# Seven block products in place of eight in the MLP up-projection of a fp32 decoder step

## The chip, the cores and the metric
One NeuronCore of a Trainium2 chip. The metric is the device time of one execution in microseconds; the kernel before takes 1240.2 us (median of three runs, 1237.94 to 1240.45).

## The reference
One inference step of a trunk with two layers and d_model 1024, for a prompt of 512 tokens and 8 x 4 sample tokens that share all weights (544 token columns in all). Each layer has a token mixer (sliding-window attention, then a short gated convolution) beside a memory cross-attention, an output projection, and an MLP. What the change touches is the MLP:

```python
x = x + o @ p["w_out"][i]
hm = _rms_norm(x, p["norm_mlp"][i])
x = x + jnp.square(jax.nn.relu(hm @ p["w_up"][i])) @ p["w_down"][i]
```

`w_up` is 1024 x 4096 and `w_down` 4096 x 1024, all in fp32.

## The kernel before
Activations are kept transposed, [128 partitions, 8 feature blocks, 544 tokens]; the residual is `X` (`x_res` in the profile). Every fp32 product is made from parts in the reduced type fp32r: an operand is split into `hi` (a copy rounded to fp32r, made by ScalarE) and `lo` (what is left, made by VectorE), and hi*hi, hi*lo and lo*hi are added in PSUM.

Weights come in duos of 256 output columns (1 MB each) through a stage buffer with two halves, `stage[:, d]`; a quad is two duos. SyncE (`weights`, L369) loads a duo as soon as the lo part of the one before it in the same half has been made (`w_los`). ScalarE makes `w_hi` (`split_hi`, L974), VectorE `w_lo` (`split_lo`, L702, the subtraction L705).

`panel` (L403) makes one block of 128 output features for all tokens: 8 blocks of the inner dimension x 3 parts x 2 halves of 272 tokens, 48 matmuls at L419, into one of two PSUM slots `zps` (two banks each). VectorE takes the slot (`z_free`).

The MLP of a layer (`mlp`, L621) runs over four groups of 1024 hidden features. A group (`mlp_group`, L612) has an up stage of 8 panels over `act_hl[1 - l]` and a down stage of 8 panels over `act_hl[l]`: 384 matmuls each. In the up stage VectorE takes relu times `rstd` (L836), ScalarE squares it (L1077) and makes the hi part (L972), VectorE the lo part (`hidden_lo`, L825). In the down stage VectorE adds the panel to `X` (`residual`, L753).

Ahead of the MLP `out_proj` (L605) has 8 panels. After each, VectorE adds it to `X`, ScalarE makes the hi part of gain times `X` (`norm_hi`), VectorE the lo part (`norm_lo`, L745), and GpSimd adds up the squares (`sum_squares`, L1213, instructions L1221 to L1224). During the first up panel a sum over partitions (`colsum`), a root (L989) and a reciprocal (L722) give `rstd`.

Each engine runs its own instruction list in the order written, and they meet only in semaphores. The order of the work is the order of the lists.

## Time and profile before

| | us |
|---|---|
| median of three runs | 1240.2 |
| the profiled execution, its own time | 1238.45 |
| its span, first to last instruction | 1236.7 |
| TensorE busy in matmuls | 1203.8 (97%) |
| VectorE / ScalarE / GpSimd busy | 595.4 / 396.8 / 216.3 |
| mean granted TensorE clock | 0.990 of full |

The profile is of one execution. Busy times are sums of instruction durations of an engine; a matmul's end is modelled, and matmuls overlap, so the pace of TensorE is read from the starts of its matmuls and from the chain of waits, not from its busy share. "PEld" is TensorE's weight load. A line of the chain names the engine, the output tile and the source line that were on the path.

### The profile page before, as it was taken

What the parts mean: (1) busy time and instruction counts of PE and PEld (TensorE: products, weight loads), DVE (VectorE), ACT (ScalarE), POOL (GpSimd) and SP (SyncE); (2) the same over time, 40 slices, a digit from 0 to 9 for tenths busy, and PEclk for the clock granted to TensorE, in tenths of its full rate; (3) what the DMA queues carried; (4) which work ended last, traced back from release to release, by engine and by line L of the source; (5) the groups of instructions that cost most, each with busy time, mean ns of one, the idle gap of its engine ahead of it and who ended that gap; (6) DMA issues with size and microseconds to landing.
All of it is one profiled execution on the core that took longest, in us unless ns stands there. A gap on an engine that the chain in (4) does not pass through costs nothing.

```text
span 1236.7 us, 21836 instructions
## 1 busy us (share of the span) xinstructions
PE 1203.8 (97%) x9436; PEld 1164.1 (94%) x9436; DVE 595.4 (48%) x749; ACT 396.8 (32%) x578; POOL 216.3 (17%) x198
## 2 busy tenths in 40 slices
PE   4899899999999999999999999999999999999998
PEld 4899656999999999999999999999999999999998
DVE  7899765454333423424456645655342432333331
ACT  7332676324213213313332223323321421321320
POOL 7736644330000000000041212242000000000000
PEclk9999889999999999999999999999999999999999
DMA  7433431322222222221222322221222222122221
GB/s 276 164 107 114 140 116 56 137 103 68 103 75 97 97 75 92 77 102 68 102 75 96 137 69 69 70 103 68 103 79 93 75 98 102 68 102 77 93 95 45
DMA packets 22853, 120.16 MB, mean 97 GB/s; under 512 B 2676, under 2 KB 6644, under 8 KB 9732
## 3 DMA queue, kind: packets, MB, share of 16 engines
q1 hardware_dynamic: 17892, 100.93, 23.5%
q0 software_dynamic: 1632, 10.54, 2.3%
q10 hardware_dynamic: 3264, 7.74, 1.8%
q8 instruction: 50, 0.82, 0.3%
q14 instruction: 15, 0.12, 0.0%
HBM read 111.29 MB, written 5.69 MB: 95 GB/s over the span
## 4 chain that ended last, share of the span: by engine, by line
PE 87%; DVE 8%; POOL 1%; DMA 1%; issue 1%; ACT 1%; ACTq 0%; DVEq 0%; POOLq 0%
PE zps L419 80%; DVE tmp L730 2%; DVE w_lo L705 2%; PE tps L528 2%; PE ops L556 1%; PE ops L588 1%; PE zps L483 1%; DVE act_lo L858 1%; POOL sm L1246 1%; DVE act_lo L745 1%; DMA tmp<-z 1%; DVE z L715 0%; PE ops L572 0%; DVE rstd L722 0%; DVE sm L777 0%
## 5 line engine op out<-in xcount | busy, mean ns | idle before, releaser
L419 PE MATMUL zps<-act_hi,w_hi 128*128 128x272 f32 (+1 forms) x2880 | 608.0, 290 | 2.5 <-DVE w_lo L870 2.2
L419 PE MATMUL zps<-act_hi,w_lo 128*128 128x272 f32 (+1 forms) x2880 | 601.9, 289 | 0.0
L419 PE MATMUL zps<-act_lo,w_hi 128*128 128x272 f32 (+1 forms) x2880 | 600.2, 288 | 0.0
L419 PEld LDWEIGHTS zps<-act_hi,w_hi 128*128 128x128 f32 x2880 | 457.0, 189 | 7.5 <-DVE w_lo L870 2.9
L419 PEld LDWEIGHTS zps<-act_lo,w_hi 128*128 128x128 f32 x2880 | 456.3, 189 | 0.1
L419 PEld LDWEIGHTS zps<-act_hi,w_lo 128*128 128x128 f32 x2880 | 453.3, 189 | 0.0
L705 DVE TENSOR_TENSOR w_lo<-w_stage,w_hi 128x2048 fp32r<-128x2048 f32 x91 | 216.6, 2380 | 127.4 <-ACT w_hi L972 127.3
L972 ACT ACTIVATE w_hi<-w_stage 128x2048 fp32r<-128x2048 f32 (+1 forms) x93 | 175.5, 1888 | 277.1 <-PE zps L419 249.4
L753 DVE TENSOR_TENSOR x_res<-zps,x_res 128x544 f32<-128x544 f32 x80 | 57.9, 724 | 227.1 <-PE zps L419 226.3
L1077 ACT ACTIVATE tmp<-tmp 128x544 f32<-128x544 f32 x64 | 42.3, 661 | 246.9 <-DVE tmp L836 246.9
L836 DVE SCALAR_TENSOR_TENSOR tmp<-zps,rstd 128x544 f32<-128x544 f32 x64 | 46.2, 722 | 152.4 <-PE zps L419 152.4
L1246 POOL TENSOR_SCALAR sm<-sm,st 128x256 f32<-128x256 f32 (+2 forms) x55 | 54.5, 1003 | 117.1 <-DVE st L784 117.0
L1221 POOL TENSOR_TENSOR pacc<-x_res 128x544 f32<-128x544 f32 x4 | 4.9, 1214 | 363.4 <-DVE x_res L753 363.4
L972 ACT ACTIVATE act_hi<-x_res,con 128x544 fp32r<-128x544 f32 x32 | 23.9, 747 | 103.3 <-DVE x_res L753 103.3
L730 DVE RECIPROCAL tmp<-tmp 128x544 f32<-128x544 f32 (+1 forms) x16 | 49.5, 3097 | 8.0 <-ACT tmp L989 8.0
L1015 ACT ACTIVATE sm<-sm,st 128x257 f32<-128x257 f32 (+3 forms) x88 | 42.0, 480 | 29.4 <-DVE st L777 29.3
L1224 POOL TENSOR_TENSOR pacc<-pacc,psq 128x544 f32<-128x544 f32 x28 | 50.2, 1793 | 2.2
L825 DVE TENSOR_TENSOR act_lo<-tmp,act_hi 128x544 fp32r<-128x544 f32 x64 | 45.9, 717 | 6.3 <-ACT act_hi L972 6.3
L1223 POOL TENSOR_TENSOR psq<-x_res 128x544 f32<-128x544 f32 x28 | 33.8, 1208 | 69.8 <-DVE x_res L753 69.3
L972 ACT ACTIVATE act_hi<-tmp 128x544 fp32r<-128x544 f32 x64 | 42.2, 659 | 2.0
L745 DVE SCALAR_TENSOR_TENSOR act_lo<-x_res,con,act_hi 128x544 fp32r<-128x544 f32 x32 | 32.4, 1012 | 21.3 <-ACT act_hi L972 21.3
L972 ACT ACTIVATE pt<-tps 128x512 f32<-128x512 f32 (+1 forms) x41 | 22.4, 559 | 37.1 <-PE tps L528 37.0
(116 smaller groups left out, 530.2 us busy)
## 6 DMA issues: line engine op xcount, KB each, us to landing
w_stage<-wst SPq DMA_DIRECT2D x92, 1024.0 KB, 4.9
kx<-xkT POOLq DMA_DIRECT2D x4, 1024.0 KB, 5.3
vx<-xv POOLq DMA_DIRECT2D x4, 1024.0 KB, 7.0
x_res<-xT ACTq DMA_DIRECT2D x1, 2176.0 KB, 11.0
tmp<-z ACTq DMA_DIRECT2D x32, 68.0 KB, 2.0
yT<-x_res ACTq DMA_DIRECT2D x8, 272.0 KB, 2.0
memx<-memT SPq DMA_DIRECT2D x2, 512.0 KB, 4.7
vb<-swav POOLq DMA_DIRECT2D x1, 1024.0 KB, 7.5
```

What stands on the lines that cost most here:

```text
L419: mm = pe.matmul(zps[slot][:, h, 0:n], w_[:, d, k, w:w + 128], r_[:, k, c0 + h * n:c0 + (h + 1) * n], start=(j == 0 and i == 0), stop=(j = ...
L705: dve.tensor_tensor(w_lo[:, d], stage[:, d], w_hi[:, d].bitcast(f32), ALU.subtract).then_inc(w_los[d], 1)
L730: link(dve.reciprocal(tmp[:, 3, 0:cols], tmp[:, 2, 0:cols]))
L745: dve.scalar_tensor_tensor(out=lo[:, k, :], in0=X[:, k, :], scalar=gain(norm, k), in1=hi[:, k, :].bitcast(f32), op0=ALU.mult, op1=ALU.subt ...
L753: dve.tensor_tensor(halves(X[:, m, :]), zp(p % 2), halves(X[:, m, :]), ALU.add).then_inc(z_free[p % 2], 1)
L825: dve.tensor_tensor(lo[:, m, :], tmp[:, 3 + m % 2, :], hi[:, m, :].bitcast(f32), ALU.subtract).then_inc(u_lo, 1)
L836: dve.scalar_tensor_tensor(out=halves(tmp[:, m % 2, :]), in0=zp(m % 2), scalar=0.0, in1=halves(rstd[:, :]), op0=ALU.max, op1=ALU.mult).the ...
L972: return act.activation(out, in_, ACT.Copy, **kw)
L1015: ins = act.activation(sm[b][:, u, 0:w], sm[b][:, u, 0:w], ACT.Exp, bias=st[:, b, 0, u:u + 1], scale=-1.0, accum_out=st[:, b, 1, u:u + 1])
L1077: act.activation(tmp[:, 3 + m % 2, :], tmp[:, m % 2, :], ACT.Square).then_inc(u_sq, 1)
L1224: ins = pool.tensor_tensor(pacc[:, 0:cols], pacc[:, 0:cols], psq[:, 0:cols], ALU.add)
L1246: ins = pool.tensor_scalar(sm[at][:, u, 0:w], sm[at][:, u, 0:w], st[:, at, 2, u:u + 1], None, ALU.mult)
```

## The change
The up stage of a group is made as a block product with seven multiplications in place of eight (the Winograd form of Strassen's scheme). The tokens are cut into two halves of 272, the inner dimension into pairs of neighbouring 128-blocks (four pairs, index `a`), and the 256 outputs of a duo into two blocks. Per duo there are seven `product`s of 4 pairs x 3 parts = 12 matmuls of 128x128x272, 84 in place of 96; the count of matmuls of a group falls from 768 to 720.

The products need sums of blocks:

- On the weight side four sums per duo, 128 x 512 each. GpSimd makes S1 and S2 (`sums_12`, two dependent additions), VectorE S3 and S4 (`sums_34`). The hi and lo parts are then made of S1 and S2 together, of S3 and S4 together, of A12 and A22 together (128 x 1024 each) and of A11 (128 x 512); 3584 columns per duo where there were 2048.
- On the activation side seven forms per pair, made once per layer in `out_proj`: per pair five operations of 128 x 272 on VectorE, five hi parts on ScalarE and five lo parts on VectorE.
- On the output side partial sums of products are copied out of PSUM by ScalarE (`copy_t1`, `copy_u5`, `copy_u2`, 128 x 272 each), while later products go on accumulating in the same bank, and VectorE adds them (`take_c11`, `take_c12`, `take_c22`).

`rstd` no longer stands in the up stage: since the relu is squared, 1/mean-square is applied to the output of the down stage (`scaled_residual`, a multiplication and an addition of 128 x 544 where there was one addition). The root on ScalarE falls away; `colsum` moves behind the up stage of the first group, and VectorE makes the scaled mean and the reciprocal (`mean_square`) ahead of the first residual of the down stage. Relu becomes ScalarE's. The cross-attention keys of layer 1 are loaded by GpSimd later (up to the last group of layer 0).

The order on TensorE for a duo n (a group has four) is as follows; the first group of a layer waits in addition for the forms.

```diff
-                for m in range(8):
-                    panel(q + m // 4, m % 4, *act_hl[1 - l], ready=first if m == 0 else None)
-                    if m == 0 and stat:
-                        colsum(stat, NT)
...
+                product_1(q, l, u0, 0, fresh)
+                for n in range(4):
+                    u, new = u0 + n, fresh and n == 0
+                    product_5(q, l, u, n, new)
+                    product_6(l, u, n, new)
+                    if n < 3:
+                        product_1(q, l, u + 1, n + 1, False)
+                        product_7(l, u, n, new)
+                        product_2(q, l, u, n, new, early)
+                    else:
+                        product_2(q, l, u, n, new, early)
+                        product_7(l, u, n, new)
+                    product_3(l, u, n, new)
+                    product_4(l, u, n, new)
+                if stat:
+                    colsum(stat, NT)
```

What each product waits for (`u` counts duos):

```diff
+            def product_1(q, l, u, n, fresh):
+                pe.wait_ge(w_lo_a11, u + 1)
...
+            def product_5(q, l, u, n, fresh):
+                pe.wait_ge(w_lo_s12, u + 1)
...
+            def product_6(l, u, n, fresh):
+                pe.wait_ge(t1_out, u + 1)
...
+            def product_2(q, l, u, n, fresh, early):
+                pe.wait_ge(w_los[n % 2], q + (n // 2 + 1))
...
+            def product_7(l, u, n, fresh):
+                pe.wait_ge(w_lo_s34, u + 1)
+                pe.wait_ge(u2_out, u + 1)
...
+            def product_3(l, u, n, fresh):
+                pe.wait_ge(u5_out, u + 1)
...
+            def product_4(l, u, n, fresh):
+                pe.wait_ge(c22_out, u + 1)
```

ScalarE's list in the up stage:

```diff
+                for n in range(4):
+                    u = u0 + n
+                    if n == 0:
+                        copy_t1(u, 0, early)
+                    hi_s34(q, u, n)
+                    if n:
+                        squared_1(q, u - 1, u0 * 2 + 2 * (n - 1), n - 1, early)
+                        relu_21(q, u0 * 2 + 2 * (n - 1), n - 1, early)
+                    hi_a12_a22(q, u, n)
+                    if n == 0:
+                        hi_a11(q, u + 1, 1)
+                    else:
+                        hidden_1_hi(l, u - 1, n - 1)
+                    copy_u5(u, n, early)
+                    copy_u2(q, u, n)
+                    if n < 3:
+                        hi_s12(q, u + 1, n + 1)
+                    else:
...
+                        copy(w_hi[:, 0], stage[:, 0]).then_inc(w_his[0], 1)
+                    if n:
+                        square_21(q, u - 1, n - 1)
+                        hidden_2_hi(q, l, u - 1, n - 1)
+                    if n < 3:
+                        copy_t1(u + 1, n + 1, early)
+                    if n < 2:
+                        hi_a11(q, u + 2, n + 2)
```

VectorE's list in the up stage, and the sums on both engines:

```diff
+                for n in range(4):
+                    u = u0 + n
+                    lo_s34(u)
+                    lo_a12_a22(q, n)
+                    if n == 0:
+                        lo_a11(u + 1, 1)
+                    else:
+                        hidden_lo(l, u0 * 2 + 2 * (n - 1), 2 * (n - 1))
+                    if n < 3:
+                        lo_s12(u + 1)
+                    else:
+                        split_lo(q + 2, 0)
+                    if n:
+                        hidden_lo(l, u0 * 2 + 2 * (n - 1) + 1, 2 * (n - 1) + 1)
+                    take_c22(u, n)
+                    if n < 3:
+                        sums_34(u + 1, n + 1)
+                    take_c11(u, n)
+                    if n < 2:
+                        lo_a11(u + 2, n + 2)
+                    take_c12(q, u, n)
...
+            def sums_34(u, n):
+                d = n % 2
+                dve.wait_ge(w_sum12, u + 1)
+                dve.tensor_tensor(wsum[:, 2], w_block(d, 0, 0), w_block(d, 1, 0), ALU.add)
+                dve.tensor_tensor(wsum[:, 3], wsum[:, 1], w_block(d, 0, 1), ALU.add).then_inc(w_sum34, 1)
...
+            def sums_12(q, u, n):
+                d = n % 2
+                pool.wait_ge(w_in[d], (q + n // 2) * 16 + 16)
...
+                pool.tensor_tensor(wsum[:, 0], w_block(d, 1, 0), w_block(d, 1, 1), ALU.add).then_inc(w_sum1, 1)
+                pool.wait_ge(w_sum1, u + 1)
+                pool.tensor_tensor(wsum[:, 1], wsum[:, 0], w_block(d, 0, 0), ALU.add).then_inc(w_sum12, 1)
```

VectorE's list in the last panels of `out_proj`, with the forms (ScalarE's list has `hi_s12` and `hi_a11` at m = 6 and the hi parts of the forms behind each panel; GpSimd has `sums_12` at m = 6 between its squares):

```diff
+                    elif m == 6:
+                        lo_s12(u0)
+                        lo_a11(u0, 0)
+                        sums_34(u0, 0)
                     residual(q0, m)
                     taken(dve, q0 + m // 4, m % 4)
-                    norm_lo(n, m, norm)
+                    a = m // 2
+                    if m % 2 == 0:
+                        raw_even(l, norm, a)
+                        form_lo(l, norm, a, 1)
+                        form_lo(l, norm, a, 2)
+                    else:
+                        raw_odd(l, norm, a)
+                        for step in (3, 4, 5):
+                            form_lo(l, norm, a, step)
```

## Rows read from the trace of the kernel before
**Rows 1.** The page: TensorE's busy time, and the chain's shares by engine.
```profile
PE 1203.8 (97%) x9436; PEld 1164.1 (94%) x9436; DVE 595.4 (48%) x749; ACT 396.8 (32%) x578; POOL 216.3 (17%) x198
...
PE 87%; DVE 8%; POOL 1%; DMA 1%; issue 1%; ACT 1%; ACTq 0%; DVEq 0%; POOLq 0%
```
**Rows 2.** The chain in order of time (start, length, what), MLP of layer 0.
```profile
274.32 384.86 PE zps L419 x3072
```
**Rows 3.** Busy time by stretch: one looped group, up and down.
```profile
370.70:466.90 96.20, 96.20 (x770) 96.20 (x769) 34.72 (x33) 25.44 (x24) 0.00 (x0) 1.00 0.26 88
```
**Rows 4.** Groups of instructions by shape: count, busy us, mean ns, idle before.
```profile
L705 DVE TENSOR_TENSOR w_lo<-w_stage,w_hi 128x2048 fp32r<-128x2048 f32 x91 | 216.6, 2380 | 127.4 <-ACT w_hi L972 127.3
L972 ACT ACTIVATE w_hi<-w_stage 128x2048 fp32r<-128x2048 f32 x91 | 173.5, 1907 | 277.1 <-PE zps L419 249.4 <-DVE x_res L753 19.4 <-issue 8.3
...
L836 DVE SCALAR_TENSOR_TENSOR tmp<-zps,rstd 128x544 f32<-128x544 f32 x64 | 46.2, 722 | 152.4 <-PE zps L419 152.4
...
L722 DVE RECIPROCAL rstd<-tmp 128x544 f32<-128x544 f32 x4 | 14.2, 3554 | 6.6 <-ACT tmp L989 6.6
...
L989 ACT ACT_TABLE_LOAD x3 | 3.8, 1283 | 0.1
...
L717 DVE TENSOR_TENSOR tmp<-zps,rstd 128x256 f32<-128x256 f32 x8 | 3.3, 414 | 0.0
...
L972 ACT ACTIVATE w_hi<-w_stage 128x1024 fp32r<-128x1024 f32 x2 | 2.0, 1039 | 0.0
```
**Rows 5.** Timeline (start, us, engine line), TensorE: first matmuls of an up panel.
```profile
273.95 0.61 PE L419 MATMUL zps<-act_hi,w_hi 128*128 128x272 f32 x2
```
**Rows 6.** Timeline, VectorE, at the end of that panel and in a looped group.
```profile
280.37 0.72 DVE L836 SCALAR_TENSOR_TENSOR tmp<-zps,rstd 128x544 f32<-128x544 f32 x1 [0.88 <-PE zps L419]
...
376.59 0.72 DVE L836 SCALAR_TENSOR_TENSOR tmp<-zps,rstd 128x544 f32<-128x544 f32 x1 [5.19 <-PE zps L419]
377.23 0.71 DVE L825 TENSOR_TENSOR act_lo<-tmp,act_hi 128x544 fp32r<-128x544 f32 x1
380.53 2.29 DVE L705 TENSOR_TENSOR w_lo<-w_stage,w_hi 128x2048 fp32r<-128x2048 f32 x1 [2.59 <-ACT w_hi L972]
```
**Rows 7.** Timeline, ScalarE, the same looped group.
```profile
377.34 0.66 ACT L1077 ACTIVATE tmp<-tmp 128x544 f32<-128x544 f32 x1 [4.49 <-DVE tmp L836]
378.04 0.66 ACT L972 ACTIVATE act_hi<-tmp 128x544 fp32r<-128x544 f32 x1
378.60 1.90 ACT L972 ACTIVATE w_hi<-w_stage 128x2048 fp32r<-128x2048 f32 x1
```
**Rows 8.** Weight loads by SyncE (L373): from issue to landing.
```profile
DMA to landing us min/median/max: 4.8/4.9/6.6
```
**Rows 9.** Timeline, GpSimd: an addition of 128x544 by itself and one beside VectorE.
```profile
28.11 1.35 POOL L1224 TENSOR_TENSOR pacc<-pacc,psq 128x544 f32<-128x544 f32 x1
...
30.77 3.28 POOL L1224 TENSOR_TENSOR pacc<-pacc,psq 128x544 f32<-128x544 f32 x1
```
**Rows 10.** Timeline, VectorE, beside the second of them.
```profile
29.66 3.17 DVE L705 TENSOR_TENSOR w_lo<-w_stage,w_hi 128x2048 fp32r<-128x2048 f32 x1
```
**Rows 11.** Timeline, VectorE, the last residual of the first output projection.
```profile
267.43 0.72 DVE L753 TENSOR_TENSOR x_res<-zps,x_res 128x544 f32<-128x544 f32 x1 [3.47 <-PE zps L419]
```
**Rows 12.** Timeline, GpSimd, squares of that block (ends at 271.20).
```profile
269.47 1.73 POOL L1224 TENSOR_TENSOR pacc<-pacc,psq 128x544 f32<-128x544 f32 x1
```
**Rows 13.** Timeline, TensorE: the first matmul behind a short gap and behind a longer one.
```profile
33.23 0.44 PE L454 MATMUL ops<-con,tmp 128*128 128x128 f32 x2 [1.39 <-DVE tmp L717]
...
39.31 0.66 PE L454 MATMUL ops<-con,tmp 128*128 128x128 f32 x2 [2.78 <-DVE memv L739]
```
**Rows 14.** Stretches of TensorE: busy us (count), granted clock, DMA share, GB/s.
```profile
32.30:35.70 3.40, 2.47 (x21) 1.00 0.44 120
...
39.10:42.50 3.40, 3.19 (x15) 0.50 0.00 0
```

More of the change, by code:

```diff
@@ L854, in memory_lo @@
+                g = GROUPS - 1
+                mlp_group(q0 + 4 * g, l, 16 * l + 4 * g, 32 * l + 8 * g, then=then, more=False)
             def memory_lo(k):
@@ new lines, in out_proj @@
+            def out_proj(q0, l, norm):
+                for m in range(8):
+                    if m < 6:
+                        split_next(q0 + m // 4, m % 4)
+                    else:
+                        if m == 6:
+                            hi_s12(q0 + 2, 16 * l, 0)
+                            hi_a11(q0 + 2, 16 * l, 0)
+                    taken(act, q0 + m // 4, m % 4)
+                    for step in ((1, 2), (3, 4, 5))[m % 2]:
+                        form_hi(l, norm, m // 2, step)
@@ new lines, in copy_t1, with copy_u5, copy_u2 @@
+            def copy_t1(u, n, early):
+                if not early or n >= 2:
+                    act.wait_ge(c11_out, u - 1)
+                act.wait_ge(prod[1], u + 1)
+                copy(t1_buf(n), bank_b(n)).then_inc(t1_out, 1)
+            def copy_u5(u, n, early):
+                if not early or n >= 1:
+                    act.wait_ge(c22_out, u)
+                act.wait_ge(prod[5], u + 1)
+                copy(u5_buf, bank_c(n)).then_inc(u5_out, 1)
+            def copy_u2(q, u, n):
+                if n >= 2:
+                    act.wait_ge(z_free[0], q * 2 + (n - 1))
+                else:
+                    act.wait_ge(z_free[0], q * 2)
+                act.wait_ge(prod[6], u + 1)
+                copy(u2_buf(n), bank_b(n)).then_inc(u2_out, 1)
@@ new lines, in squared_1, with hidden_1_hi @@
+            def squared_1(q, u, h, n, early):
+                if not early or n >= 1:
+                    act.wait_ge(u_lo, h - 1)
+                act.wait_ge(z_free[0], q * 2 + (n + 1))
+                act.activation(tmp[:, 3, :], tmp[:, 0, :], ACT.Relu).then_inc(u_relu, 1)
+                act.wait_ge(u_relu, u + 1)
+                act.activation(tmp[:, 3, :], tmp[:, 3, :], ACT.Square).then_inc(u_sq, 1)
+            def hidden_1_hi(l, u, n):
+                act.wait_ge(u_sq, u + 1)
+                copy(act_hl[l][0][:, 2 * n, :], tmp[:, 3, :]).then_inc(u_hi, 1)
```

336 lines of the change are left out of this document (274 added, 62 removed).

## The prediction
> **What bounds the kernel now.** I began with the page's busy times and the shares of the chain [rows 1]: TensorE has 97% of the span and 87% of the chain. The chain in order of time [rows 2] then shows the MLP of layer 0 as one piece: 3072 matmuls in 384.86 us with nothing between them, so 0.1253 us each and 6.01 us for a panel of 48. The reader is to see that no other engine appears in that piece. The stretch of one looped group [rows 3] says the same from the other side: 96.2 us, in which VectorE is busy for 34.7 and ScalarE for 25.4. So TensorE's count of matmuls is the time of the MLP, and VectorE and ScalarE have room, but only as long as none of their results is late. The groups by shape [rows 4] give the prices of the conversions and the timelines [rows 5 to 7] the prices of a hand-over.
>
> **What is removed.** 48 of 768 matmuls per group, eight groups (two layers): 48 x 0.1253 = 6.0 us a group, 48.1 us in all. The new matmuls have the old shape (128x128x272) and the old parts, so I keep the pace. If nothing else moved: 1238.45 - 48.1 = 1190. All below is about how much of this comes through.
>
> **Prices of an instruction and a hand-over.** ScalarE: 1.90 for 2048 columns, 1.04 for 1024, 0.66 for 544 [rows 4, 7]; on that line 0.6 for 512 and 0.42 for 272. VectorE: 2.29 for 2048, 0.72 for 544, 0.41 for 256 [rows 4, 6], so 1.22 for 1024, 0.69 for 512, 0.43 for 272. Behind an unrelated instruction the next starts some 0.08 us before the one ahead ends (376.59 + 0.72 against 377.23) on VectorE and 0.10 (378.04 + 0.66 against 378.60) on ScalarE; behind one that it depends on, 0.03 after it (377.34 + 0.66 against 378.04) [rows 6, 7]. From TensorE to VectorE: the panel that starts at 273.95 has its slots filled by 280.06 (48 x 0.1253, and 0.1 for its slow first pair), its reader starts at 280.37, so 0.3 [rows 5, 6]. From VectorE back to TensorE the same 0.1 for the first pair and as much for the wait: 0.2. A weight duo lands 4.9 us after its issue [rows 8]; with 0.2 for SyncE, 5.1 after its half of the stage is free.
>
> **The up stage of an ordinary group.** A product of 12 matmuls is 1.50 us, a duo 10.5, the stage 336 x 0.1253 = 42.1 against 48.1 before. I walk the three lists by hand from t = 0, the end of the last down panel.
>
> *Start.* S1, S2 and A11 were converted during panel 6 and 7, so products 1 and 5 run to 3.0. ScalarE's first entry is copy_t1, which waits for product 1 (1.8 to 2.2); only behind it come S3/S4 (to 3.1), A12/A22 (to 4.1) and A11 of the next duo (to 4.6). VectorE follows: 4.4, 5.5, 6.1. Product 6 ends at 4.5, and product 1 of duo 1, which needs that last lo part, starts at 6.3: TensorE stands for 1.8 us.
> *Duo 0 to 2.* Then products 7, 2, 3, 4 are in step up to 13.8. What could be late is u2 before product 7 (ready 17.7, wanted 18.3 in duo 1; 28.2 against 28.8 in duo 2), A11 of the duo after next (its duo lands at 10.6, its lo part is ready at 12.7, wanted 16.8; 23.8 against 27.3), and c22 (20.7 against 22.8). No stall, but margins of 0.6.
> *Duo 3.* Product 2 needs A12/A22, which ScalarE reaches behind S3/S4 (33.6 to 34.7), two activations of 544 and one of 272: hi at 37.2, lo at 38.4, product 2 at 38.6 instead of 37.8 (0.8 late). c22 stands on VectorE behind split_lo of the down duo (1.90 on ScalarE from 38.4, 2.29 on VectorE to 42.6) and a hidden_lo: ready at 43.6 where product 4 wants it at 43.1, 0.7 late. The stage ends at 45.3. The lo part of the last hidden block comes at about 48.9, wanted in the first down panel after 42 matmuls, at 50.6: covered.
> Every list has more waits per instruction than before, with values worked out in the loop. Rows of before show this only where an instruction of 0.66 us covers it (377.34 to 378.04, no added time [rows 7]); with instructions of 0.4 the cover is thinner. Below: nothing. Above: a tenth on each of some 17 ScalarE instructions of a duo would eat its room. I take 0.6 us a group, near the lower end, since the row nearest to it shows none. So 45.9 against 48.1: 2.2 us a group, 17 us in eight.
>
> VectorE has about 8.9 us of work a duo (three of 1.22, two of 0.72, three of 0.69, four of 0.43) and ScalarE 8.5 (three of 1.04, four of 0.66, five of 0.42, one of 0.6) in a window of 10.5 to 11.4: this is tight, and a rival below rests on it.
>
> **GpSimd's two sums beside VectorE.** Alone, an addition of 544 took 1.35 us; beside VectorE's subtraction of 2048 it took 3.28, and that subtraction 3.17 instead of 2.29 [rows 4, 9, 10]. So the pair of sums of 512 is worth 2.6 to 6.2 us, of a duo's 10.5. S1/S2 of duo 2 can start at 11.8 (behind w_sum34) and are wanted by ScalarE at 17.4; those of duo 3 start at 22.5 and are wanted at 28.0: covered up to 5.5 us, which is most of that range. VectorE loses up to 38% on what lies beside them, some 0.9 us a duo, in a place where its results are 2 to 3 us early. I take nothing here for an ordinary group. The Trainium skill, GPSIMD Engine Reference, section Specifications, says that GpSimd shares its SBUF interfaces with VectorE and that they contend where VectorE has two SBUF inputs. The trace agrees (3.17 against 2.29 on such a subtraction); by the rule every lo part and weight sum of VectorE would be exposed while GpSimd works, and none of the additions that read PSUM.
>
> **The start of a layer (twice).** t = 0 is the end of the last out_proj panel. Before, TensorE went on without a gap, since the first up panel takes the blocks one by one. After panel 5 (-12.0) its residual ends at -11.0; GpSimd needs 3.0 for its squares (compare 268.15, end of a residual, with 271.20 [rows 11, 12]) and then 2.7 to 3.4 for S1/S2: -5.2. ScalarE and VectorE convert S1/S2 and A11 to -2.3, VectorE sums S3/S4 to -1.1, and only then takes panel 6 (ready at -5.7). Its forms end at 1.5, panel 7 is taken at 2.1, D7, D6, T4 to 3.4; ScalarE makes hi parts to 5.2 and only then copy_t1 (5.5). Product 6 starts at 5.7 instead of 3.0 (2.7 us), and product 1 of duo 1 waits for S3/S4, A12/A22 and A11 behind the lo parts of the forms (VectorE to 6.5, then 7.7, 8.9, 9.5): 9.7, another 2.5. Against the ordinary group the stage ends 3.4 us later; with GpSimd's squares and sums lying beside those VectorE instructions 0.4 more: 3.8 a layer, 7.6 in two. mean_square costs VectorE 0.7 + 3.55 [rows 4] behind the last hidden_lo: 49.6 + 3.8 to 57.7; split_lo and the residual then free slot 0 at 61.4, wanted by panel 2 at 62.6 (45.9 + 3.8, 0.9 for colsum, two panels): just covered. The root on ScalarE that goes, with its table load of 1.28, was hidden [rows 2, 4]. The second VectorE instruction of each residual is hidden in panels of 6.01 except at the very end: +0.7 once. The moved key load has some 40 us ahead of its reader: nothing.
>
> **The clock.** Behind a gap of 2.78 us the granted clock was 0.50 (1.2 of 2.4 GHz) in the stretch from 39.1 to 42.5, and 15 matmuls ran in it where 28 do at full clock; behind a gap of 1.39 it stayed at 1.00 [rows 13, 14]. So one fall costs about 1.6 us. The gap of 1.8 in an ordinary group lies nearer to the one that did nothing, the gaps of 2.7 and 2.5 near the one that did. I take one fall among the four gaps at the layers' starts and an even chance of one more anywhere: 1.5 x 1.6, so 2.5 us.
>
> **Sum**, against the profiled execution's own 1238.45: -17 + 7.6 + 0.7 + 2.5 = -6, so 1232. It lies 1.75 under the median of the runs (1240.2), less than the terms are sure of; I leave it at 1232 (factor 0.993).
>
> **Rivals.**
> *A, the hand-overs hold better (0.15).* If copy_t1 and the late c22 cost half of what I walk, and no clock falls: 4.1 us a group won, 32.8, less 8.3 + 2: 1238.45 - 22.5 = 1216. For: many instructions start before the one ahead has ended. Against: the first stall is a plain order in ScalarE's list.
> *B, ScalarE and VectorE set the pace of the up stage (0.24, slower).* The place is duo 1 to 3; it decides from the point where the work of a duo with its waits passes 10.5 us on either engine. ScalarE: 8.5 and a tenth for each of its 17 waits is 10.2; at 0.2 it is 11.9. VectorE: 8.9 and 0.9 beside GpSimd is 9.8. At 11.5 a duo the stage is 1.8 + 4 x 11.5 + 1.5 = 49.3, 1.2 more than before: 8 x 1.2 + 8.3 + 2.5 = +20, 1259. For: margins of 0.6 us, and in-order lists in which one late result delays all behind it. Against: dependent instructions in the loop followed each other in 0.03 us.
> *C, the clock falls in each ordinary group too (0.08).* Six more at 1.6: 1232 + 9 = 1241, no change.
> *D, a table load between Relu and Square (0.02).* One load is 1.28 us [rows 4]; with two changes a duo ScalarE has 2.6 us more, 11.1 at least, and with four 13.6: from 1255 up to over 1330. Against: in before Copy and Square alternate with no load. The Trainium skill, ScalarE: Activation LUTs, section on table sets, says that relu and copy are in every set; no run here has shown Relu, and by that rule nothing would be loaded.
> *E, the start of a layer costs twice what I walk (0.06)*, by the queue behind residual 6: 1240.
>
> **How the numbers follow.** The forecast (0.45) has its own range of 1224 to 1239: a stall more or less of 0.8 us a group and a clock fall or two. What a measurement can tell from no change is 0.2%, 2.5 us. Faster: nearly all of the forecast and A, 0.60. Same: C, E and the upper edge of the forecast, 0.15. Slower: B, D and what is left of them, 0.25. The range of 8 in 10 reaches from inside A to inside B: 1214 to 1256.
>
> **What would show it.** Right: 5760 matmuls in the MLPs at 0.125 us while they run; a gap of about 2 us on TensorE 4.5 us into each up stage, ended by VectorE's lo part of A11; small ones before product 2 and product 4 of the fourth duo; two gaps of 2.5 to 3 at each layer's start, the first ended by copy_t1; no gap in the down stages. Wrong: gaps in every duo before product 7 or 2 (B), clock under 1.00 in the middle groups (C), table loads between L419's stretches (D), a pace above 0.125 inside a product.

## The result

The changed kernel takes 1251.1 us (median of 4 runs, 1250.2 to 1251.9) where the kernel before took 1240.3 beside it: a ratio of 1.0089, 95% interval 1.0071 to 1.0107. It is slower by 0.9%. The forecast was 1232 us, "faster". The profiled execution took 1251.88 us, its span is 1250.1.

Below, "before" is the kernel before and "after" the changed kernel. The page of the changed kernel (engines: busy us, share of the span, instructions; then the chain's shares), to stand beside [rows 1]:

```profile
PE 1181.8 (95%) x9052; PEld 1130.1 (90%) x9052; DVE 828.8 (66%) x1103; ACT 501.5 (40%) x855; POOL 305.0 (24%) x262
...
PE 59%; DVE 19%; ACT 8%; issue 7%; DMA 4%; POOL 3%; ACTq 0%; DVEq 0%; SPq 0%; POOLq 0%
```

The 384 matmuls are gone (9436 - 9052), but TensorE is no longer 87% of the chain: VectorE has 19%. The next question is where. Stretches of the changed kernel (length, then busy us and count for PE, PEld, DVE, ACT, POOL; granted clock, DMA share, GB/s). The first is a looped group from down stage to down stage and answers [rows 3]; the second runs from the start of the output projection of layer 0 to the first down stage of the MLP; the other three lie in and after the output projections:

```profile
423.00:517.10 94.10, 91.52 (x722) 90.67 (x722) 57.50 (x68) 37.73 (x57) 11.00 (x8) 1.00 0.26 91
220.50:328.70 108.20, 97.91 (x725) 95.79 (x726) 84.85 (x99) 46.41 (x74) 31.88 (x23) 0.94 0.22 76
...
272.80:279.60 6.80, 5.56 (x23) 4.92 (x22) 6.51 (x8) 0.48 (x2) 4.63 (x4) 0.51 0.00 0
283.00:289.80 6.80, 4.62 (x21) 4.29 (x21) 4.83 (x6) 3.00 (x5) 0.00 (x0) 0.51 0.36 119
860.00:877.00 17.00, 11.58 (x48) 10.94 (x49) 12.36 (x14) 7.06 (x13) 6.16 (x5) 0.51 0.18 62
```

and the kernel before over the same work as the second of them:

```profile
219.00:316.30 97.30, 97.30 (x775) 97.13 (x774) 45.56 (x39) 32.28 (x33) 20.79 (x15) 1.00 0.30 107
```

Two things are to be read here. An ordinary group takes 94.1 where it took 96.2. The start of a layer (output projection and first up stage) takes 108.05 us by the first matmuls of its stages (220.36 to 328.41), in layer 1 109.1 (805.78 to 914.87); before, it took 97.2. The balance closes: two starts are 10.9 and 11.9 longer, six ordinary groups 2.0 shorter each (94.2 on the mean), together +10.8, and the medians differ by 10.8.

The timeline of TensorE of the changed kernel (start, us, engine, line, operation, tiles; in brackets the idle time before and who ended it) shows the gaps of the first up stage, and last the one that begins 4.5 us into an ordinary up stage:

```profile
272.40 0.84 PE L678 MATMUL zps<-xf,wf 128*128 128x272 f32 x3 [2.83 <-issue]
...
275.65 1.27 PE L678 MATMUL zps<-xf,wf 128*128 128x272 f32 x4 [1.05 <-DVE xf L999]
...
282.08 0.90 PE L678 MATMUL zps<-xf,wf 128*128 128x272 f32 x5 [2.66 <-ACT tmp L1222]
...
286.75 1.05 PE L678 MATMUL zps<-xf,wf 128*128 128x272 f32 x3 [2.19 <-DVE wf L851]
...
477.04 0.64 PE L678 MATMUL zps<-xf,wf 128*128 128x272 f32 x3 [1.41 <-DVE wf L851]
```

The first gap, 3.0 us, stands ahead of product 1 of duo 0. The profile names no releaser for it ("issue"), but by the kernel product 1 waits for the PSUM slot of panel 6, and residual 6, which frees it, ends at 272.30 (its row is below), 0.1 ahead of the first matmul. The second lies inside product 1 and is ended by the forms of block 6; the third stands ahead of product 6 (`copy_t1`), the fourth ahead of product 1 of duo 1 (lo part of A11).

Start to start, less the pace of 0.125, the gaps of the first duos of layer 0 are 3.0, 1.4, 3.0 and 2.5 us, and 0.7 in the output projection: 10.6. In layer 1 they are 3.0, 2.0, 3.0, 1.9 and 0.8: 10.7. Beside them 92 matmuls (23 + 21 + 48) ran in the stretches at half clock: at 0.125 more each that is up to 5.5 us in layer 0 and 6.0 in layer 1. With the two small gaps of duo 3 (1.2) this makes up to 17.3 and 17.9 over the bare 91.2 us (97.2 less 48 matmuls); measured are 16.9 and 17.9.

VectorE, the changed kernel, in the output projection and at the end of it:

```profile
233.47 0.50 DVE L982 SCALAR_TENSOR_TENSOR tmp<-x_res,con,tmp 128x272 f32<-128x272 f32 x1
234.01 1.22 DVE L985 SCALAR_TENSOR_TENSOR tmp<-x_res,con,tmp 128x272 f32<-128x272 f32 x1
235.32 1.41 DVE L987 SCALAR_TENSOR_TENSOR tmp<-x_res,con,tmp 128x272 f32<-128x272 f32 x1
...
242.50 0.72 DVE L902 TENSOR_TENSOR x_res<-zps,x_res 128x544 f32<-128x544 f32 x1
...
256.43 0.72 DVE L902 TENSOR_TENSOR x_res<-zps,x_res 128x544 f32<-128x544 f32 x1
...
271.58 0.72 DVE L902 TENSOR_TENSOR x_res<-zps,x_res 128x544 f32<-128x544 f32 x1
272.33 1.29 DVE L976 TENSOR_SCALAR tmp<-x_res,con 128x272 f32<-128x272 f32 x1
273.66 1.52 DVE L977 SCALAR_TENSOR_TENSOR tmp<-x_res,con,tmp 128x272 f32<-128x272 f32 x1
```

and GpSimd at the same times:

```profile
233.58 1.34 POOL L1633 TENSOR_TENSOR psq<-x_res 128x544 f32<-128x544 f32 x1 [4.81 <-DVE x_res L902]
235.00 1.43 POOL L1634 TENSOR_TENSOR pacc<-pacc,psq 128x544 f32<-128x544 f32 x1
...
272.38 1.09 POOL L1633 TENSOR_TENSOR psq<-x_res 128x544 f32<-128x544 f32 x1 [4.87 <-DVE x_res L902]
273.55 1.34 POOL L1634 TENSOR_TENSOR pacc<-pacc,psq 128x544 f32<-128x544 f32 x1
```

An operation of 0.50 us (L982) takes 1.22 and 1.41 (L985, L987, the same form) when an instruction of GpSimd has just begun, and ends 0.3 us after that one does. Such lengths look like a turn waited for and not like a shared rate; the experiments test it. With several such turns per pair of blocks, the residuals of blocks 2 and 4 lie 13.9 us apart (242.50, 256.43) where TensorE makes two panels in 12.0. VectorE falls behind and reaches block 6 at 271.58, 2 us after the last panel.

### The profile page after: what moved, and what is told of

It is laid out like the page before. It is cut to its first block, busy times and chain, and to the rows that moved or that the text cites. A ratio compares the mean times of both kernels' runs of the same rounds, so it can differ in the third digit from the quotient of the medians.

```text
span 1250.1 us, 22258 instructions
## 1 busy us (share of the span) xinstructions
PE 1181.8 (95%) x9052; PEld 1130.1 (90%) x9052; DVE 828.8 (66%) x1103; ACT 501.5 (40%) x855; POOL 305.0 (24%) x262
## 4 chain that ended last, share of the span: by engine, by line
PE 59%; DVE 19%; ACT 8%; issue 7%; DMA 4%; POOL 3%; ACTq 0%; DVEq 0%; SPq 0%; POOLq 0%
PE zps L478 44%; PE zps L678 7%; DMA w_stage<-wst 3%; ACT wf L1222 3%; DVE tmp L879 2%; DVE wf L858 2%; DVE w_lo L829 2%; PE tps L587 2%; PE ops L615 1%; DVE wf L851 1%; ACT w_hi L1222 1%; ACT tmp L1397 1%; PE zps L542 1%; PE ops L647 1%; PE ops L678 1%
## 5 line engine op out<-in xcount | busy, mean ns | idle before, releaser
L478 PE MATMUL zps<-act_hi,w_hi 128*128 128x272 f32 (+1 forms) x1856 | 396.7, 292 | 3.7 <-DVE w_lo L1120 2.2
L478 PE MATMUL zps<-act_hi,w_lo 128*128 128x272 f32 (+1 forms) x1856 | 390.5, 289 | 0.0
L478 PE MATMUL zps<-act_lo,w_hi 128*128 128x272 f32 (+1 forms) x1856 | 389.6, 289 | 0.0
L678 PE MATMUL zps<-xf,wf 128*128 128x272 f32 x2304 | 313.9, 296 | 32.4 <-DVE wf L851 12.3
L678 PEld LDWEIGHTS zps<-xf,wf 128*128 128x128 f32 x2304 | 303.1, 194 | 39.5 <-DVE wf L851 14.3
L478 PEld LDWEIGHTS zps<-act_hi,w_hi 128*128 128x128 f32 x1856 | 296.4, 189 | 9.1 <-DVE w_lo L1120 2.9
L478 PEld LDWEIGHTS zps<-act_lo,w_hi 128*128 128x128 f32 x1856 | 295.8, 190 | 0.1
L478 PEld LDWEIGHTS zps<-act_hi,w_lo 128*128 128x128 f32 x1856 | 294.0, 190 | 0.0
L829 DVE TENSOR_TENSOR w_lo<-w_stage,w_hi 128x2048 fp32r<-128x2048 f32 x59 | 141.0, 2389 | 47.1 <-ACT w_hi L1222 46.8
L1222 ACT ACTIVATE wf<-w_sum 128x1024 fp32r<-128x1024 f32 x64 | 67.7, 1058 | 98.0 <-PE zps L478 60.4
```

Of the source, the lines that this page charges most:

```text
L478: mm = pe.matmul(zps[slot][:, h, 0:n], w_[:, d, k, w:w + 128], r_[:, k, c0 + h * n:c0 + (h + 1) * n], start=(j == 0 and i == 0), stop=(j = ...
L678: mm = pe.matmul(bank, wf_hl[pw][:, fw, a, :], x_form(l, px, fx, a)[:, 0, :], start=(begin and a == 0 and j == 0), stop=(a == KC // 2 - 1 ...
L829: dve.tensor_tensor(w_lo[:, d], stage[:, d], w_hi[:, d].bitcast(f32), ALU.subtract).then_inc(w_los[d], 1)
L1222: return act.activation(out, in_, ACT.Copy, **kw)
```

## The experiments

Two explanations stood at the outset, beside two narrower ones that the expectations call R1 (only the place of S1/S2 behind the squares is to blame) and R2 (the forms are simply that much work for VectorE). *Lock* (L): two-tensor instructions of GpSimd keep VectorE's instructions out for their whole length, and that makes the start of a layer long. *Order:* the lists of ScalarE and VectorE put the wrong thing first at the start. Each version is given by its ratio to the kernel before in the same session, and by the length of the two starts (97.2 before, 108.05 and 109.1 after) and the mean of the six ordinary groups (96.2 before, 94.2 after).

**No squares at the start** (`s_no_squares`): GpSimd leaves out its squares of blocks 0 to 6, only block 7 is squared, so the mean square is not the right one.

```diff
                     x = src[:, k, 0:cols]
+                    if n in (3, 5):
+                        if k == KC - 1:
+                            ins = pool.tensor_tensor(pacc[:, 0:cols], x, x, ALU.mult)
+                        continue
```

> The changed kernel without seven of the eight squares and sums of squares that GpSimd makes beside each out_proj (only block 7 is squared, so the mean square is not the right one). Theory L (GpSimd's two-tensor instructions hold up VectorE's instructions with two SBUF inputs until they end): the 272-wide raw and form instructions fall from 1.2 to 1.6 us to about 0.45, the chain of two out_proj panels (13.9 us between the residuals of blocks 2 and 4) falls to 10.3 and TensorE's 12.0 sets the pace again; 7 to 9 us a layer, 1233 to 1237 in all. Rival R1 (only the place of S1/S2 behind the squares is to blame, the first gap of 3.0 us): 3 us a layer, 1245. Rival R2 (the forms are simply that much work for VectorE): under 1 us a layer, 1249 or more.

Measured: 1237.7 us, ratio 0.9979 (0.9965 to 0.9993); starts 100.9 and 99.3, so 8.5 us less on the mean; ordinary groups as after. The three operations of 0.50, 1.22 and 1.41 above are here:

```profile
232.09 0.50 DVE L982 SCALAR_TENSOR_TENSOR tmp<-x_res,con,tmp 128x272 f32<-128x272 f32 x1
232.63 0.50 DVE L985 SCALAR_TENSOR_TENSOR tmp<-x_res,con,tmp 128x272 f32<-128x272 f32 x1
233.24 0.50 DVE L987 SCALAR_TENSOR_TENSOR tmp<-x_res,con,tmp 128x272 f32<-128x272 f32 x1
```

The residuals are 12.0 us apart, and in the first up stage two gaps are left (3.4 and 2.2 us) where the prediction has its 2.7 and 2.5. R2 falls: the work of the forms is all still there. GpSimd's squares are worth 8.5 us a start, as theory L expected (7 to 9), and the larger part of what the forecast lacked; the time is 0.7 above the range given.

**The same count of instructions, one tensor each** (`s_one_input`): the squares and their additions become scalings by 2.

```diff
+                    if n in (3, 5):
+                        if k == 0:
+                            link(pool.tensor_scalar(pacc[:, 0:cols], x, 2.0, None, ALU.mult))
+                            continue
+                        link(pool.tensor_scalar(psq[:, 0:cols], x, 2.0, None, ALU.mult))
+                        ins = pool.tensor_scalar(pacc[:, 0:cols], psq[:, 0:cols], 2.0, None, ALU.mult)
```

> The changed kernel with each of GpSimd's squares beside out_proj replaced by an instruction on one tensor (times 2.0) of the same width and count, so the mean square is not the right one. If any GpSimd instruction holds VectorE up, the raw and form instructions keep their 1.2 to 1.6 us and the time stays near 1251. If only GpSimd instructions with two tensors do, they fall to 0.45 and the time to 1233 to 1237. R1 sees no change (S1/S2 still wait their turn): 1250.

Measured: 1242.5 us, ratio 1.0020 (0.9999 to 1.0041); starts 103.6 and 103.7. Groups by shape of this run (count, busy us, mean ns, idle):

```profile
L1635 POOL TENSOR_SCALAR pacc<-psq 128x544 f32<-128x544 f32 x14 | 22.5, 1606 | 1.2
...
L977 DVE SCALAR_TENSOR_TENSOR tmp<-x_res,con,tmp 128x272 f32<-128x272 f32 x8 | 6.0, 755 | 0.3
```

GpSimd works longer (1.6 to 1.7 us an instruction where its two-tensor ones took 1.1 to 1.4 at the start of a layer), and yet VectorE loses 0.25 us on L977 and not 0.8 (0.50 undisturbed, 1.29 on the mean after). So it isn't only that GpSimd is busy; how many tensors its instructions read counts more. More than half of the gain of the run before (5.0 of 8.5 us a start) comes. The time lies between the two that were expected (1251, and 1233 to 1237): one-tensor instructions hold VectorE up less, but they do hold it up.

**S1 and S2 earlier** (`s_sums_early`): `if k == 6` in `with_sums` becomes `if k == 4`.

> The changed kernel with GpSimd's S1 and S2 of a layer's first duo made ahead of the squares of block 4 in place of block 6. R1: S1/S2 are ready when panel 5 ends, the gap of 3.0 us ahead of the first product closes, 1245. L: ScalarE and VectorE are busy with the forms of block 5 until 266.3 and 268.4 us, so lo_s12 comes about 1 us earlier and no more: 1248 to 1251.

Measured: 1250.8 us, ratio 1.0068 (1.0047 to 1.0089); starts 107.3 and 107.3, ordinary groups as after. The place of the two sums in GpSimd's list is worth at most 1.3 us of the some 10 that are looked for. R1 (1245 us) falls.

**Squares later** (`s_late`): GpSimd makes the sums of the first duos and then the squares beside the first up stage, behind the last form; the full result.

```diff
+                    if k == 0:
+                        for i in range(2):
+                            sums_12(q0, 16 * l + i, i)
+                        pool.wait_ge(x_los, 20 * (l + 1))
...
+                    if k in (3, 6):
+                        sums_12(q0, 16 * l + 1 + k // 3, 1 + k // 3)
```

> The changed kernel, full result, with GpSimd's list reordered: S1/S2 of duos 0 and 1 first, the squares of all eight blocks only when the forms are made, spread over the first up stage of the layer. L: as without squares in out_proj, with 1 to 3 us given back where the squares meet VectorE's lo parts in the up stage: 1235 to 1240. R1: 1245 (S1/S2 early). R2: 1250.

Measured: 1253.1 us, ratio 1.0104 (1.0080 to 1.0128); starts 108.3 and 109.0. VectorE of this run in the first up stage:

```profile
272.31 1.84 DVE L847 TENSOR_TENSOR wf<-w_sum,wf 128x1024 fp32r<-128x1024 f32 x1 [0.41 <-ACT wf L1222]
274.07 2.11 DVE L858 TENSOR_TENSOR wf<-w_stage,wf 128x1024 fp32r<-128x1024 f32 x1
276.11 1.81 DVE L851 TENSOR_TENSOR wf<-w_stage,wf 128x512 fp32r<-128x512 f32 x1
```

The output projection is now free of gaps, but the lo parts of S3/S4, A12/A22 and A11 take 1.84, 2.11 and 1.81 (1.22, 1.22 and 0.69 by themselves), and the A11 of duo 1, which is on the path, is awaited for 5.0 us. The loss moved with the squares; in this place they cost as much as in the old one. The expectation of 1235 to 1240 us missed by 13 us at least: it gave the squares 1 to 3 us in the up stage, and they took back the whole gain there.

**Order in an ordinary group** (`s_order`): ScalarE's copy of T1 of duo 0 goes behind S3/S4 and A12/A22.

```diff
                     u = u0 + n
-                    if n == 0:
-                        copy_t1(u, 0, early)
                     hi_s34(q, u, n)
...
                     if n == 0:
+                        copy_t1(u, 0, early)
                         hi_a11(q, u + 1, 1)
```

> One edit in ScalarE's list of an up stage: the copy of T1 of duo 0 stands behind the hi parts of S3/S4 and of A12/A22 instead of ahead of them. The theory says that the gap of about 1.6 us ahead of product 1 of duo 1 is in every ordinary group ScalarE's queue order (the hi of A11 is made behind these), so the gap shrinks to under 0.5 us and the start of a layer changes little: 8 groups by 1.1 to 1.6 us, 1237 to 1243 us against 1251.1. The rival says that the gap is bound by the release of the bank or by VectorE's lo part; then another wait takes its place at once, the copy of T1 comes late for product 6, and the time is 1249 to 1254 us.

Measured: 1243.5 us, ratio 1.0030 (1.0015 to 1.0044); ordinary groups 93.2, so 1.0 us less each; starts 108.3 and 107.5. TensorE of this run, where [0.63] answers the 1.41 of after:

```profile
473.67 0.52 PE L678 MATMUL zps<-xf,wf 128*128 128x272 f32 x2 [0.63 <-DVE wf L851]
```

The place was right and the rival (1249 to 1254 us) falls; the size is a little short of what was expected, with 0.4 to 0.8 us of the gap left, start to start, where under 0.5 was expected, and 1243.5 us for 1237 to 1243. A11 is still the third in VectorE's list; with it ahead of A12/A22 (`s_gp_best` below, together with other changes) no gap is left in this place.

**Order at the start** (`s_start`): S1/S2 at block 4; splits, A11 and S3/S4 ahead of the forms of the odd block; T1 of duo 0 ahead of the last forms.

```diff
-                    if m < 6:
-                        split_next(q0 + m // 4, m % 4)
...
                         raw_odd(l, norm, a)
+                        if m in (1, 3):
+                            split_next(q0 + (m + 1) // 4, (m + 1) % 4)
+                        if m == 5:
+                            lo_s12(u0)
+                            lo_a11(u0, 0)
+                            sums_34(u0, 0)
                         for step in (3, 4, 5):
```

> Only the start of a layer changes: S1 and S2 are made two blocks earlier, the splits of the next weights stand ahead of the forms of the odd block on ScalarE and VectorE, and the copy of T1 of duo 0 stands ahead of the last forms; GpSimd's squares stay. If the 12.2 us that a start costs more are for a good part the order of the two lists (the serial chain residual, raw sums, forms, split), 3 to 6 us of each start come back: 1239 to 1245 us. If they are the waits between VectorE's instructions with two SBUF inputs and GpSimd's, the order changes little: 1248 to 1253 us, with gaps ahead of products 1 and 6 of duo 0 still 2 to 3 us each.

Measured: 1244.8 us, ratio 1.0052 (1.0031 to 1.0073); starts 105.65 and 104.0, so 3.8 us less. Order has a part too, of the size that was expected; but the waits for VectorE are still there (the waits of TensorE in this run's first up stage: who, sum, times, longest):

```profile
PE zps L678 <- DVE xf L999: 4.4, 2, 2.7
PE zps L678 <- DVE wf L851: 4.2, 1, 4.2
```

**All four sums on VectorE** (`s_dve_sums`): `sums_12` moves from GpSimd's list into VectorE's.

```diff
+            def dve_sums_12(q, u, n):
...
+                dve.tensor_tensor(wsum[:, 0], w_block(d, 1, 0), w_block(d, 1, 1), ALU.add).then_inc(w_sum1, 1)
+                dve.wait_ge(w_sum1, u + 1)
+                dve.tensor_tensor(wsum[:, 1], wsum[:, 0], w_block(d, 0, 0), ALU.add).then_inc(w_sum12, 1)
```

> VectorE makes all four sums of weight blocks, GpSimd makes only the squares. It asks what the split of the sums between two engines is worth in an ordinary group. If GpSimd's two additions hold up VectorE (1.75 and 1.97 us where 0.69 and 1.22 are wanted), VectorE has them done for the same price by itself: ordinary groups within 1 us of 94.1 and the whole within 6 us of 1251. If VectorE has no room for two more additions of some 0.7 us in 10.5 us of a duo, each duo loses about 1 us: 32 by 1, 1275 to 1290 us.

Measured: 1249.4 us, ratio 1.0085 (1.0068 to 1.0102); ordinary groups 93.7, half a microsecond less than after. One looped group of this run:

```profile
421.15:514.80 93.65, 91.28 (x723) 90.62 (x721) 59.21 (x76) 37.96 (x57) 0.00 (x0) 1.00 0.26 90
```

VectorE has eight instructions of 0.69 more (5.5 us) and is busy for only 1.7 us more than in the looped group after (57.50): 3.8 us of what the split saved was paid in turns (after, single instructions of 0.69, 1.22 and 0.73 us take 1.75, 1.97 and 1.35 in that group, and in this run none does). The split of the sums between the two engines is worth nothing in time.

**Squares by ScalarE, added up by GpSimd** (`s_act_sq`), the full result.

```diff
+                if k >= 2:
+                    act.wait_ge(s_p, (KC - 2) * l + k - 1)
+                dst = pacc if k == 0 else psq
+                act.activation(dst[:, 0:NT], X[:, k, :], ACT.Square).then_inc(s_a, 1)
```

> The squares of the new residual stream are made by ScalarE (Square, 768 wide, one after the forms of each block), and GpSimd only adds them up: 7 two-tensor instructions of GpSimd in a start of a layer in the place of 15, the full computation. If the waits between GpSimd's and VectorE's two-input instructions are the cause, about half of them go and the time falls between 1251 (all squares) and 1237.7 (no squares): 1241 to 1246 us. If ScalarE's order is what is short at the start, eight squares of some 0.8 us come on top of it there and the time rises to 1252 to 1262 us.

Measured: 1243.2 us, ratio 1.0030 (1.0013 to 1.0046); starts 104.1 and 104.7, so 4.2 less for half of GpSimd's two-tensor instructions gone; the time is inside the range of the lock (1241 to 1246). The squares are 544 columns wide and not 768 as the expectation says, and took 0.64 us each.

**The orders together** (`s_gp_best`), squares on GpSimd: `s_order` and `s_start`, A11 of duo 1 ahead of A12/A22 in both lists (at the start ahead of S3/S4 too), and in duo 3 A12/A22 and C22 ahead of the activation work.

> The orders put together, squares and two of the four sums still on GpSimd (the full result): S1 and S2 two blocks earlier, splits ahead of the forms, the copy of T1 and the A11 of duo 1 ahead of S3/S4 and A12/A22 in both lists, and the A12/A22 and C22 work of duo 3 ahead of the activation work of duo 2. The two order edits gave 0.9979 and 0.9967 of the seven-product kernel's time by themselves (about 6.5 us and 5 us); added up, and with the A11 of duo 1 earlier, 1233 to 1240 us. If the start of a layer is bound by the waits with GpSimd's instructions, the gain at the start doesn't come and the time stays at 1240 to 1245 us.

Measured: 1229.7 us, ratio 0.9907 (0.9885 to 0.9930); starts 101.9 and 102.1, ordinary groups 92.6. That is below the expected 1233 to 1240.

**The same with the squares on ScalarE** (`s_best`).

> The same orders, with the squares made by ScalarE and only added up by GpSimd (the full result). If the two causes (order, and two-input instructions of GpSimd beside VectorE's) add up, a start of a layer costs 4 to 7 us over an ordinary group in the place of 14.3, and the ordinary group gains another 1.2 us: 1225 to 1233 us. If one cause only hid behind the other, no more than 2 us below the version with all squares on GpSimd.

Measured: 1221.9 us (median of 5), ratio 0.9849 (0.9829 to 0.9869); starts 99.1 and 99.2, ordinary groups 92.6. This version beats both kernels: 1.5% under the kernel before. Its start of a layer and its looped group, to be held against the rows of after:

```profile
218.90:318.00 99.10, 94.15 (x725) 92.93 (x724) 74.28 (x99) 50.27 (x81) 21.87 (x15) 0.98 0.23 80
410.40:502.80 92.40, 91.24 (x722) 90.61 (x722) 57.11 (x68) 37.78 (x57) 10.98 (x8) 1.00 0.26 92
```

The two causes nearly add up. Relative to after, a start gains 4.2 us by ScalarE's squares, 6.6 by the orders and 9.4 of these 10.8 by both. The whole kernel gains 0.59% (1.0089 to 1.0030) by the one, 1.82% (to 0.9907) by the other and 2.40% (to 0.9849) by both. By the test on record too (a start 4 to 7 us over an ordinary group, against no more than 2 us below `s_gp_best`): the start is 6.5 over, and the time 7.8 below. Neither cause hid behind the other. Leaving out the squares altogether (8.5 a start) was not tried together with the orders.

**The disputed cost by itself** (`s_lock`). VectorE runs rows of one instruction alone, then beside GpSimd's two-tensor products of 128x544 (`by`, first row), then beside its one-tensor scalings (`by`, second row).

> The disputed cost by itself, nothing of the layer computed: VectorE runs rows of instructions (a 272-wide one with two inputs from SBUF, a 272-wide one with one input, a 512-wide addition of two SBUF inputs, a 544-wide addition of PSUM and SBUF), each alone, beside GpSimd's two-tensor products and beside its one-tensor scalings. The theory that whole instructions exclude each other says 0.45 to 0.5 us alone, 1.6 to 1.9 us from start to start beside two-tensor products (one GpSimd instruction of 1.2 to 1.4 between any two), under 0.8 us beside one-tensor ones, and no change for the one-input and the PSUM form. The prediction's rule of a shared rate says at most 0.45/0.62 = 0.73 us for the first.

The timeline of VectorE (start, length of the whole row, form, count):

```profile
63.25 5.72 DVE L139 SCALAR_TENSOR_TENSOR stt_alone<-x_res,y_src 128x272 f32<-128x272 f32 x16 [47.92 <-DMA o_cs<-x_res]
69.23 19.17 DVE L139 SCALAR_TENSOR_TENSOR stt_by<-x_res,y_src 128x272 f32<-128x272 f32 x16 [0.26 <-POOL marks L170]
91.64 7.46 DVE L139 SCALAR_TENSOR_TENSOR stt_by<-x_res,y_src 128x272 f32<-128x272 f32 x16 [3.25 <-POOL marks L170]
105.33 3.46 DVE L141 TENSOR_SCALAR ts_alone<-x_res 128x272 f32<-128x272 f32 x16 [6.23 <-POOL marks L170]
109.04 17.77 DVE L141 TENSOR_SCALAR ts_by<-x_res 128x272 f32<-128x272 f32 x16 [0.26 <-POOL marks L170]
129.01 6.91 DVE L141 TENSOR_SCALAR ts_by<-x_res 128x272 f32<-128x272 f32 x16 [2.20 <-POOL marks L170]
142.14 4.90 DVE L143 TENSOR_TENSOR two_alone<-x_res,y_src 128x512 f32<-128x512 f32 x8 [6.22 <-POOL marks L170]
147.30 12.06 DVE L143 TENSOR_TENSOR two_by<-x_res,y_src 128x512 f32<-128x512 f32 x8 [0.26 <-POOL marks L170]
161.56 6.64 DVE L143 TENSOR_TENSOR two_by<-x_res,y_src 128x512 f32<-128x512 f32 x8 [2.20 <-POOL marks L170]
174.43 5.14 DVE L145 TENSOR_TENSOR psum_alone<-zps,x_res 128x544 f32<-128x544 f32 x8 [6.22 <-POOL marks L170]
179.83 5.14 DVE L145 TENSOR_TENSOR psum_by<-zps,x_res 128x544 f32<-128x544 f32 x8 [0.26 <-POOL marks L170]
190.49 5.14 DVE L145 TENSOR_TENSOR psum_by<-zps,x_res 128x544 f32<-128x544 f32 x8 [5.53 <-POOL marks L170]
```

and GpSimd's: its two rows beside the first form and its two beside the PSUM form:

```profile
69.23 22.22 POOL L161 TENSOR_TENSOR psq<-x_res 128x544 f32<-128x544 f32 x18
...
91.58 13.56 POOL L163 TENSOR_SCALAR psq<-x_res 128x544 f32<-128x544 f32 x8
...
179.75 10.55 POOL L161 TENSOR_TENSOR psq<-x_res 128x544 f32<-128x544 f32 x10
...
190.43 12.31 POOL L163 TENSOR_SCALAR psq<-x_res 128x544 f32<-128x544 f32 x8
```

| VectorE's form, us per instruction | alone | beside two-tensor | beside one-tensor |
|---|---|---|---|
| 272, two inputs in SBUF | 0.36 | 1.20 | 0.47 |
| 272, one input (TENSOR_SCALAR) | 0.22 | 1.11 | 0.43 |
| 512, two inputs in SBUF | 0.61 | 1.51 | 0.83 |
| 544, PSUM and SBUF | 0.64 | 0.64 | 0.64 |

Beside two-tensor instructions one VectorE instruction passes for each of GpSimd's, and both engines are held up. GpSimd's own pace is read beside the PSUM form, which loses nothing: 10.55 / 10 = 1.05. While VectorE's rows run, a turn (one instruction of each) takes 1.11, 1.20 and 1.51 us for VectorE's 0.22, 0.36 and 0.61: GpSimd's 1.05 and VectorE's own length, less 0.15 to 0.22 in which the two overlap. A shared rate (3.17 / 2.29 = 1.38 times as long) would have given 0.50 for the first form; the expectation's 0.73 divides by 0.62 in place of multiplying by 1.38, and is still far from 1.20.

Beside one-tensor instructions it isn't a turn of the whole length: the VectorE instruction that begins 0.06 behind GpSimd's takes 0.87 for 0.43, and the next runs its 0.43 while the same instruction of GpSimd is still going.

```profile
91.58 1.57 POOL L163 TENSOR_SCALAR psq<-x_res 128x544 f32<-128x544 f32 x1
91.64 0.87 DVE L139 SCALAR_TENSOR_TENSOR stt_by<-x_res,y_src 128x272 f32<-128x272 f32 x1 [3.25 <-POOL marks L170]
92.43 0.43 DVE L139 SCALAR_TENSOR_TENSOR stt_by<-x_res,y_src 128x272 f32<-128x272 f32 x1
```

Three of the guesses on record fail: the first form takes 0.36 alone and not 0.45 to 0.5; beside two-tensor instructions it takes 1.20 and not 1.6 to 1.9, since both engines are quicker than was assumed (0.36 and 1.05) and overlap a little; and the form with one input isn't spared.

## Why the prediction was wrong

**Right: the ordinary group.** 45.9 us were walked for the up stage and 2.2 saved a group; measured are 2.0. The stall 4.5 us into the stage, ended by the lo part of A11, is in the trace at its place (1.6 for 1.8), those of duo 3 are too (0.5 and 0.8, walked as 0.8 and 0.7), the down stages have no gap (48.1 us), the pace is 0.125, and no table load stands in either MLP (the last of the five in the trace is at 688.1, ahead of the MLP of layer 1). Rivals A to D didn't come about: the stalls are about as long as walked (A), there is none before product 7 or 2 in duos 0 to 2 of the looped group (B), its granted clock is 1.00 (C), and no table is loaded there (D). That 1251.1 lies inside the range of 1214 to 1256 is luck: the upper end stood there for B, which did not come about.

**Right in kind: GpSimd's sums in an ordinary group.** "I take nothing here" holds for the time. VectorE lost 3.8 us a group, about the 0.9 a duo that was worked out, if by turns and not by a rate, and had the room for it.

**Wrong: the start of a layer.** The step "Against the ordinary group the stage ends 3.4 us later; with GpSimd's squares and sums lying beside those VectorE instructions 0.4 more: 3.8 a layer". Measured against the 94.2 of an ordinary group (and 48.1 of output projection for 48.1 of down stage) it is 13.9 and 14.9, or 13.0 and 14.0 without the 0.9 of `colsum`. The queue was right, residual 6 behind S1/S2, then product 6 by `copy_t1`, then product 1 of duo 1 by the lo part of A11, and these last two gaps have about their walked size (3.0 and 2.5 for 2.7 and 2.5 in layer 0, 3.0 and 1.9 in layer 1). What the walk lacks is what comes ahead of them: residual 6 was walked to 1.1 us before the end of the last panel and starts 2.0 after it, so product 1 waits 3.0 us for its PSUM slot and then 1.4 (layer 1: 2.0) for the forms of block 6, where the walk has TensorE running from 0 to 3.0. Product 6 was walked to 5.7 and starts at 12.7. The mis-sized term is the 0.4 for GpSimd. [Rows 9, 10] were read as a slowdown by a rate (2.29 to 3.17, "up to 38%"). Read again, the subtraction of 3.17 began at 29.66, GpSimd's instruction before it ended at 30.7 (29.53 + 1.16, the row below), and 30.7 + 2.29 is the end of the subtraction, within 0.2; GpSimd's 3.28 is in the same way a wait and then its 1.35. Both are a turn waited for. On an instruction of 2.29 us a turn of 0.9 looks like 38%; on the 0.50 of the forms (1.22 and 1.41) it is 140 to 180%, and the squares of a start are 15 two-tensor instructions of GpSimd. `s_no_squares` gives the price of the squares, 8.5 us a start, and leaves the two gaps that were walked: its starts are 5.8 us over an ordinary group, 4.9 without `colsum`, where 3.8 was walked.

```profile
29.53 1.16 POOL L1223 TENSOR_TENSOR psq<-x_res 128x544 f32<-128x544 f32 x1
```

The Trainium skill, SBUF — State Buffer, section "Who interferes with whom", states just this: VectorE and GpSimd share one pair of ports, whoever comes first holds it for the whole instruction, and the other waits and isn't slowed. The prediction cited the skill's milder word for it and priced it as a rate. The measurement agrees with the page in the two-tensor rows (1.20 for 0.36, nothing lost where an input is in PSUM), and goes with it that a fast one-input TENSOR_SCALAR is held up too. It differs in the one-tensor rows: these instructions of GpSimd read SBUF as well, and yet VectorE's next one lost 0.44 us (0.87 for 0.43) and the one after it nothing, while GpSimd's 1.57 was still running; on the mean that is 0.11 to 0.22 us an instruction. There the measurement decides.

**Wrong: the clock at the start.** One fall and a half at 1.6 us was taken, 2.5 in all. Granted were 30.6 us at 0.51 in the three stretches shown above, with 92 matmuls in them, up to 11.5 us. The rule "a gap of 2.8 lets it fall" held at 272.40 ([rows 13, 14] have the first case), but where further gaps followed it stayed low or fell again; and it is no rule: in `s_best`, with a gap of 1.2 and one of 2.9 in either layer, 3.4 us were at half clock in layer 0 and none in layer 1. That run also shows that the low clock comes with the gaps and goes with them.

In sum, two starts with 5.4 us more of gaps each (10.6 for the 5.2 walked, 10.8 in all) and up to 9 us of clock beyond the 2.5 are up to 19.8; the profiled execution, 1251.88, is 19.9 above the forecast. Rival E had the place ("twice what I walk, by the queue behind residual 6"), but at 0.06 and at half the size: 7.6 us a start for 13 to 14.

**Still open.** How the 9.4 us of a start divide between clock and gaps if only one of them is changed was not tried. Nor was what is left in `s_best` tried: 2.9 us up to 281.76, ahead of product 4 of duo 0. It waits for C22, which stands in VectorE's list behind the lo part of the next S1/S2, and GpSimd finishes these sums only at 279.0, behind its addition of squares.

## What to carry to other kernels

When VectorE and GpSimd both read SBUF, count turns and not shares: each two-tensor fp32 instruction of GpSimd costs the next VectorE instruction up to its whole length (0.8 to 0.9 of 1.05 us in `s_lock`) unless an input of that one is in PSUM, so short VectorE instructions suffer most, and a chain of them is where GpSimd's work must not lie. Move such work to ScalarE, as the squares here (4.2 us a start), before moving it in time (`s_late`, nothing). And when an instruction in a trace is longer than its kind, look for whose end its own end follows before a percentage is worked out of it.

## What the runs showed of the hardware

- VectorE beside GpSimd's two-tensor fp32 instructions of 544 columns (`s_lock`): one instruction of each per turn, 0.36 to 1.20 us for 272 columns with two SBUF inputs, 0.22 to 1.11 with one (TENSOR_SCALAR), 0.61 to 1.51 for 512 columns with two; beside one-tensor instructions 0.47, 0.43 and 0.83; with an input in PSUM 0.64 in every case.
- GpSimd is held up too: 1.05 us an instruction beside the PSUM form, 1.20 and 1.51 a turn beside the 272- and 512-column forms with two SBUF inputs; its one-tensor instructions 1.54 and 1.70 (12.31 and 13.56 for eight).
- ScalarE's Square of 544 columns took 0.64 us on the mean of 14 in `s_act_sq`, and where the squares were ScalarE's, the 272-wide operations of VectorE on the odd blocks (1.22 and 1.41 after) were 0.50 again.
- Four gaps of 1.9 to 3.0 us between 854.9 and 872.3 went with a granted clock of 0.51 for 17.1 us in layer 1; around a single one of 2.9 in `s_best` it was low for 3.4 us in layer 0 and not at all in layer 1. The gaps of 1.6 in every ordinary group left it at 1.00.
